# Stage ends: the second coming fill's low part moved from VectorE to GpSimd, squares in four places, pieces one block sooner

### What does this kernel compute?

```python
# first block: attention (neighborhood, then sliding window), each followed by an MLP
u = modulate(rms_norm(h, g_mix[i]), sh1, sc1)
h = h + ga1 * (attention(u @ w_qkv) @ w_o)
h = h + ga2 * squared_relu_mlp(modulate(rms_norm(h, g_mlp[i]), sh2, sc2), mlp_w1[i], mlp_w2[i])
# second block: an even mixer (differential attention, chunkwise mLSTM), then an odd mixer (gated spatial)
h = h + rmsnorm(mixer(rmsnorm(h, pre_g)), post_g)
```

### What does the change do?

The low part of the second coming fill is no longer made by VectorE at the end of a stage but by GpSimd at the start of the next one (after na, both MLPs, swa and mLSTM); for the odd mixer GpSimd makes that of the first coming fill there too. New waits keep TensorE and the loads behind it. In the MLPs and mLSTM the squares go to four places in place of two. In the MLPs VectorE makes the four pieces of the first coming fill's low part after tiles 1 to 4 in place of 2 to 5.

```diff
@@ Stats @@
     def square(self, act, k, tile):
-        if k >= 3:
-            act.wait_ge(*self.added(k - 2))
-        act.activation(self.sq[k % 2] if k else self.acc, tile, ACT.Square).then_inc(self.m.st_squared.sem)
+        n = len(self.sq)
+        if k > n:
+            act.wait_ge(*self.added(k - n))
+        act.activation(self.sq[k % n] if k else self.acc, tile, ACT.Square).then_inc(self.m.st_squared.sem)
...
-            pool.tensor_tensor(self.acc, self.acc, self.sq[k % 2], ALU.add).then_inc(self.m.st_added.sem)
+            pool.tensor_tensor(self.acc, self.acc, self.sq[k % len(self.sq)], ALU.add).then_inc(self.m.st_added.sem)
...
-        for x, part in enumerate((self.acc, self.sq[0], self.sq[1])):
+        for x, part in enumerate((self.acc, self.sq[6 % len(self.sq)], self.sq[7 % len(self.sq)])):
@@ late_stats @@
-def late_stats(m):
+def late_stats(m, more=()):
...
-    return Stats(m, (sq0, sq1), acc, rstd)
+    return Stats(m, (sq0, sq1) + tuple(quarters(t) for t in more), acc, rstd)
@@ mlp_stage @@
+        square = sb("square", [P, 2, tok])
         if layer == 0:
-            after = Stats(m, (relu[:, 0, 0, :], relu[:, 0, 1, :]), relu[:, 1, 0, :], rstd)
+            after = Stats(m, (relu[:, 0, 0, :], relu[:, 0, 1, :], square[:, 0, :], square[:, 1, :]), relu[:, 1, 0, :], rstd)
         else:
-            after = late_stats(m)
-        coming = Ahead(m, first, second, 2)
-        square = sb("square", [P, 2, tok])
+            after = late_stats(m, (square[:, 0, :], square[:, 1, :]))
+        coming = m.coming = Ahead(m, first, second, 2)
...
             @block.gpsimd
             def _(pool):
+                split_lo(pool, m, 1, 1)
                 split_lo_loop(pool, m, 8, [CHUNK] * 4, last=True)
                 after.add(pool)
...
-                        if g == "w" and 2 <= n < 6:
-                            coming.low_quarter(dve, 0, n - 2)
+                        if g == "w" and 1 <= n < 5:
+                            coming.low_quarter(dve, 0, n - 1)
...
-                coming.low(dve, 1)
@@ na_stage, end of VectorE's part @@
                 for x in range(4):
                     gated(3, x)
-                split_lo(dve, m, 1, 1)
@@ swa_stage @@
                 def load(f):
                     n, (kind, j), s = fill[f], f, slot[f]
+                    if n == 3:
+                        sp.wait_ge(*ahead.lo.at(2))
...
                 load(fills[2])
-                load(fills[3])
                 sp.dma_start(table[:, :, :].rearrange("p a n -> p (a n)"),
...
-                for f in fills[4:5]:
-                    load(f)
+                load(fills[3])
+                load(fills[4])
...
             @block.gpsimd
             def _(pool):
+                ahead.low(pool, 1)
...
-                split_lo(dve, m, 1, 1)
...
                 def need(f):
+                    if fill[f] == 1:
+                        pe.wait_ge(*ahead.lo.at(2))
@@ mlstm_stage @@
-        post = late_stats(m)
-        coming = Ahead(m, *(value_loads(m, PRE + 5 * H, s) for s in range(2)), 2)
+        post = late_stats(m, (qkd[:, :], qw[:, :]))
+        coming = m.coming = Ahead(m, *(value_loads(m, PRE + 5 * H, s) for s in range(2)), 2)
...
-                coming.low(pool, 0)
                 post.add(pool)
...
                 for k in range(KT):
                     add(H - 1, k)
-                coming.low(dve, 1)
@@ odd_stage @@
                 for n in range(2, len(fills)):
                     kind, i = fills[n]
+                    if n < 4:
+                        sp.wait_ge(*ahead.lo.at(n - 1))
...
             @block.gpsimd
             def _(pool):
+                for x in range(2):
+                    ahead.low(pool, x)
...
                         if h:
                             pe.wait_ge(*lower(2 * h + x))
+                        else:
+                            pe.wait_ge(*ahead.lo.at(x + 1))
```

More of the change, by code:

```diff
@@ L2012, in swa_stage @@
     A, D, E = m.A, m.D, m.E
-    TILES, PRE = 4, N_ADA + 3 * PAIRS + 32
+    TILES, PRE, ahead = 4, N_ADA + 3 * PAIRS + 32, m.coming
     with ExitStack() as ctx:
@@ L2417, in keys @@
                     n = use["kk", j, proj[p]]
+                    if j == 0 and p == 0:
+                        need(("kk", 0))
                     pe.wait_ge(*lin.before(n))
@@ L2600, in diff_stage @@
     A, D, E = m.A, m.D, m.E
+    ahead = m.coming
     H, TILES, PRE = 8, 4, N_ADA + 3 * PAIRS + 32 + 3 * KV_HEADS + 32
```

### Where does the old version spend its time?

The page is one execution under the profiler, slowest core; times in us unless marked ns, Lnnn a source line. Parts: engine busy times, 40 slices in busy tenths (PEclk is TensorE's granted clock), DMA queues, the critical chain, the costliest instruction groups (busy, mean ns, idle before and its releaser), DMA issues. The chain is left out here.

```text
span 2782.8 us, 38382 instructions
## 1 busy us (share of the span) xinstructions
PE 2647.6 (95%) x14846; PEld 2145.8 (77%) x14846; DVE 1497.0 (54%) x2841; ACT 1070.0 (38%) x1862; POOL 866.5 (31%) x650
## 2 busy tenths in 40 slices
PE   6899998999999999899889999999999999999997
PEld 4777776688888888666668888777778888688886
DVE  4434344687777778555664444544446444405444
ACT  4444544422222222465552322345453444442222
POOL 1211121223333333011114444333334333344554
PEclk8999999999999999999999999999999999999999
DMA  6322333223332322100103222312212222222221
GB/s 240 114 84 91 110 96 107 84 91 106 106 106 106 106 106 69 57 31 31 46 31 106 91 90 99 101 61 76 72 51 100 76 76 76 70 99 91 91 91 61
DMA packets 69652, 243.02 MB, mean 87 GB/s; under 512 B 11780, under 2 KB 29700, under 8 KB 49288
## 3 DMA queue, kind: packets, MB, share of 16 engines
q1 hardware_dynamic: 69512, 241.15, 25.4%
HBM read 239.02 MB, written 2.10 MB: 87 GB/s over the span
## 5 line engine op out<-in xcount | busy, mean ns | idle before, releaser
L248 POOL TENSOR_TENSOR w_lo<-w_raw,w_hi 128x512 fp32r<-128x512 f32 x616 | 820.3, 1364 | 1821.2 <-ACT w_hi L241 628.8
L287 PE MATMUL bank<-u_hi,w_hi 128*128 128x512 f32 (+1 forms) x1952 | 732.8, 375 | 12.5 <-DVE u_lo L547 5.0
L289 PE MATMUL bank<-u_hi,w_lo 128*128 128x512 f32 (+1 forms) x1952 | 719.4, 369 | 0.0
L288 PE MATMUL bank<-u_lo,w_hi 128*128 128x512 f32 (+1 forms) x1952 | 718.9, 368 | 0.0
L287 PEld LDWEIGHTS bank<-u_hi,w_hi 128*128 128x128 f32 x1952 | 369.3, 189 | 83.6 <-issue 16.4
L288 PEld LDWEIGHTS bank<-u_lo,w_hi 128*128 128x128 f32 x1952 | 369.3, 189 | 62.2 <-issue 2.5
L289 PEld LDWEIGHTS bank<-u_hi,w_lo 128*128 128x128 f32 x1952 | 368.6, 189 | 62.4
L1032 DVE SCALAR_TENSOR_TENSOR resid<-bank,mod,resid 128x512 f32<-128x512 f32 (+1 forms) x384 | 242.0, 657 | 141.9 <-PE bank L289 137.1
L287 PE MATMUL bank<-hid_hi,w_hi 128*128 128x512 f32 (+1 forms) x768 | 276.0, 359 | 5.7 <-DVE resid L1032 5.7
L289 PE MATMUL bank<-hid_hi,w_lo 128*128 128x512 f32 (+1 forms) x768 | 273.5, 356 | 0.0
L288 PE MATMUL bank<-hid_lo,w_hi 128*128 128x512 f32 (+1 forms) x768 | 272.6, 355 | 0.0
(11 more groups left out here) (395 smaller groups left out, 3853.0 us busy)
## 6 DMA issues: line engine op xcount, KB each, us to landing
w_raw<-stream SPq DMA_DIRECT2D x150, 1024.0 KB, 4.9
w_raw<-stream SPq DMA_DIRECT2D x56, 512.0 KB, 4.5
ada_ring<-stream SPq DMA_DIRECT2D x48, 512.0 KB, 4.7
bias<-bias SPq DMA_DIRECT2D x192, 64.0 KB, 2.2
ada_more<-stream SPq DMA_DIRECT2D x6, 1024.0 KB, 13.1
resid<-h SPq DMA_DIRECT2D x2, 1536.0 KB, 8.7
w_raw<-stream SPq DMA_DIRECT2D x8, 256.0 KB, 4.0
out<-resid SPq DMA_DIRECT2D x8, 256.0 KB, 2.0
```

Of the source, the lines that this page charges most:

```text
L248: ins = eng.tensor_tensor(m.wl[:, s, w], m.raw[:, s, w], m.wh[:, s, w].bitcast(F32), ALU.subtract)
L287: pe.matmul(out, lh, rh, start=start, stop=False)
L288: pe.matmul(out, lh, rl, start=False, stop=False)
L289: return pe.matmul(out, ll, rh, start=False, stop=stop)
```

### How long did it take before?

| | value |
|---|---|
| median of 3 runs | 2786.95 us |
| the profiled execution's own time | 2784.59 us |
| its span in the profile | 2782.8 us |
| TensorE busy | 2647.6 us (95%) |
| VectorE busy | 1497.0 us (54%) |
| ScalarE busy | 1070.0 us (38%) |
| GpSimd busy | 866.5 us (31%) |

### Faster or slower?

Change in run time: +0.89%.

The changed kernel takes 2811.69 us (median of 4 runs, 2809.11 to 2815.05) against 2786.68 us for the kernel before: the ratio is 1.0089, with a 95% interval of 1.0076 to 1.0102. It is 25.0 us slower, and lies above the range that was forecast. The profiled execution took 2815.05 us, with a span of 2813.0 us.

The account below looks back on a forecast made before the run. TensorE was taken as busy for 95% of the span, so only short stretches between stages could change. Cost 15 us less 5.5 saved gave about 9.5 us slower, 2796.5 us, range 2785 to 2804.

Parts of the forecast that it names:

- The gain in the tails: Stage ends: 1.2 us saved after sliding-window attention, 1.1 plus 0.8 after the second MLP, 2.4 after mLSTM; about 5.5 us.
- The mechanism of the cost: Stage starts: GpSimd's low parts slow VectorE instructions reading two SBUF operands, which TensorE waits for; cost 15 us in all.
- 2.5 us for each of four starts: Scaling and low parts at four stage starts: 2.5 us lost at each, 10 us, from 4.0 us per low part.
- 5 us for the odd mixer: Odd mixer: two GpSimd low parts fall on its chain of sixteen two-operand VectorE instructions, costing 5 us.
- longer instructions and a little slack: Stage starts: the reason given for taking 2.5 us per start where 4.0 us were lost per low part.
- The rival: Stage starts: scaling hardly disturbed or hidden by TensorE's pace, 5.5 us gain remains, 2781.4 us; faster by over 0.2%: 0.12.

### Why the prediction missed: right way, cost half as large as measured

**The main cause.** The change costs 25 us because GpSimd now makes its low parts beside the VectorE instructions that open each stage, and those slow from 0.74 to 1.75 us. With GpSimd's instructions at the starts cut to 64 columns, and nothing else changed, the kernel took 2783.74 us in place of 2811.69. With the low parts put back to where they were, and the rest of the change kept, it took 2785.78 us; the kernel before took 2786.55 us beside these. Of the 28.8 us that the five stage starts lose, 23.8 are VectorE's delay and 5.0 the TensorE clock that fell behind the longer waits; the shorter stage ends give back 4.1.

**The gain in the tails: in the right places, 1.4 us too large.** The forecast was 5.5 us from shorter stage ends, and none after neighborhood attention and the first MLP. The traces show 4.1 us: 1.2 after sliding-window attention (forecast 1.2), 1.0 after the second MLP (1.9), 2.0 after mLSTM (2.4), and nothing after the other two. After the second MLP the forecast added 1.1 us for the moved low part and 0.8 for the sooner pieces, and these do not add up: with the low parts put back and the rest of the change kept, 7.08 us became 6.24 there, and the move took it to only 6.13.

**The mechanism of the cost: right.** The forecast said that GpSimd's low parts would slow the VectorE instructions with two operands in SBUF at the stage starts, and that TensorE would wait for these. The traces show both: 1.75 us in place of 0.74 for such an instruction, and TensorE's first product waiting 3.3 us in place of 0.5. The Trainium skill, in GPSIMD Engine Reference, section 8 (Key points), says that GpSimd shares its SBUF interfaces with VectorE, with contention for VectorE instructions that have two SBUF inputs; this case's trace agrees, with those 1.75 us.

**The step that failed: 2.5 us for each of four starts, and 5 us for the odd mixer.** The trace before showed 4.0 us lost per low part (14 instructions in 9.73 us in place of 5.7), and the forecast cut that to 2.5 for "longer instructions and a little slack". The longer instructions did not help, and there was no slack. A VectorE instruction that meets a GpSimd piece loses about 1.0 us whether it has 256 columns (1.5 us in place of 0.47 in the trace before) or 512 (1.75 in place of 0.74 in the trace after). Four pieces delay VectorE by 3.9 us and eight by 8.3, where the forecast had 2.5 and 5. TensorE had no slack to hide it: it does one step of eight in about 1.4 us where VectorE prepares one in 1.33, and it was already waiting for the first. With 4.0 us for each of the six low parts the sum would have been 24 less 5.5, or about 18.5 us slower: 2805 us, just past the upper end of the range (2804). The clock's 5.0 us and the 1.4 us that the tails fell short make up the rest.

**The part that was missed: TensorE's clock.** The forecast had no term for it, which put it at nothing. After TensorE's wait of 3.3 us the granted clock was 0.50 (1.2 GHz of 2.4) at three of the four starts, while products were waiting. With more filling matmuls there the clock stayed at 1.00 and the time fell to 2807.2 us: 4.5 us by the medians, 5.0 us by the three stretches. The Trainium skill, in TensorE: Matmul & The Clock Gate, Part 1 (What's actually happening), says that the clock is set by how busy TensorE has been recently; the granted clock here agrees, falling from 1.00 to 0.50 behind an idle stretch. It does not fall behind every such stretch: at the start of sliding-window attention, behind a wait as long, it stayed at 1.00 in the changed kernel's profile, and in the profile with GpSimd's low parts placed behind the scaling in both MLPs it fell there and cost 2.8 us. So the 5 us are those of the profiled executions, and their share in other executions is not shown.

**The rival.** The forecast's way to the other side was 2781.4 us if the scaling were hardly disturbed. With GpSimd's work nearly left out the kernel takes 2783.74 us, so this was about the right time for a condition that did not hold.

**What stays open.** Whether the work could lie on GpSimd at some other moment is not shown. Placed behind the scaling in both MLPs, it left the first products undisturbed, but TensorE then waited 4.7 and 3.5 us for the low part itself, and the kernel took 2814.84 us.

### What carries over to other kernels?

Before work is moved to GpSimd to relieve VectorE, look at what VectorE does in the new place: instructions that read two operands from SBUF lost about 1 us for each GpSimd piece of 128x512 that they met here, and the loss counted in full where another engine waited for them. A loss read from a trace is carried into a sum as it was measured; a discount for slack needs a row that shows the slack. And a new wait of TensorE can have a price beyond its length: look at the granted clock behind it.

### What did the runs show of the hardware?

- The two engines advance almost piece by piece: 6.29 us for four GpSimd pieces beside four VectorE instructions, 12.97 us for eight beside eight. The first GpSimd piece took 1.27 us there and the others 1.71 us, and 1.26 us undisturbed. So beside pieces of 128x512 the loss goes by the number of instructions that meet, about 1.0 us each, whether VectorE's have 256 or 512 columns. It does go by GpSimd's size: beside one GpSimd instruction of 64 columns (0.32 us) two VectorE instructions took 1.51 us together in place of 1.41.
- A VectorE instruction with one operand in PSUM was not slowed: in the second MLP's last tiles, beside a GpSimd addition, the residual update took 0.73 us (0.75 us with GpSimd idle), and the low part with both operands in SBUF 1.12 us (0.68). Timeline of the kernel after, VectorE and GpSimd:

```profile
1805.78 0.73 DVE L1034 SCALAR_TENSOR_TENSOR resid<-bank,mod,resid 128x512 f32<-128x512 f32 x1
1806.44 1.12 DVE L477 TENSOR_TENSOR w_lo<-w_raw,w_hi 128x512 fp32r<-128x512 f32 x1
...
1805.46 1.56 POOL L368 TENSOR_TENSOR resid<-resid,square 128x512 f32<-128x512 f32 x1
```
